# Latent attention: values as weights, probabilities moving, even and odd key blocks in two column tiles

## The diff under test

It applies to latent attention alone (`diff` false). The outputs are made the other way round: the values of a key block (128 × 64) are the weights and the turned probabilities (128 × 128) are moved, so the result is the output with its 64 columns on partitions. Even key blocks go to partitions 0 to 63 of `o_ps` and odd ones to 64 to 127, which are two column tiles of TensorE. A narrow tile with one key block gets a product against zeros (`nothing`) for its odd half. VectorE copies both tiles' results to `oT` (`copy_o`). TensorE turns them back (`outs`, two transposes), VectorE adds the even and the odd half (`sum_out`) and then scales as before. The turned-back results need a place in `tp`, so its two banks are now handed out in rotation over five uses, "out", "front", "back", "turn", "narrow". `outs` of n − 2 stands after the wide scores of n + 1. Cut to its core:

```diff
-    FRONT, BACK = BANKS - 1, 0
+    USES = ("front", "back", "turn", "narrow") if diff else ("out", "front", "back", "turn", "narrow")
+    BEFORE = BANKS - 1
+
+    def bank(n, use):
+        return (len(USES) * n + USES.index(use)) % BANKS
...
-                def copied(n, use):
-
-                    if n < 0:
-                        return (k_copied, 3) if use == 3 else None
+                def taken(g):
+
+                    if g < 0:
+                        return (k_copied, 3) if g == -1 else None
+                    n, use = g // len(USES), USES[g % len(USES)]
                     what, part, ahead = turned(n)
-                    if use != 2:
-                        return t_copied, 3 * n + min(use, 2) + 1
+                    if use == "out":
+                        return (out_taken, n - 1) if n >= 2 else taken(g - BANKS)
+                    if use != "turn":
+                        return t_copied, 3 * n + ("front", "back", "narrow").index(use) + 1
                     if ahead < HEADS:
                         return k_copied if what == "k" else q_copied, 2 * ahead + part + 1
-                    return copied(n, use - BANKS)
+                    return taken(g - BANKS)
...
                 def outputs(n, part, js, at):
 
                     last_j = tiles_of(n)[part]
+                    if not diff:
+                        for j in js:
+                            mm = nc.tensor.matmul(o_ps[j % 2 * dv:(j % 2 + 1) * dv, 1 - part, 0:P], vs[:, n // PAIRS % 2, j, :],
+                                                  aT[:, at + j, :], start=(j < 2), stop=(j + 2 > last_j))
+                        if last_j == 0:
+                            mm = nc.tensor.matmul(o_ps[dv:2 * dv, 1 - part, 0:P], nothing[:, :], aT[:, at, :], start=True, stop=True)
+                        return mm
...
+                def outs(n, at):
+
+                    pe.wait_ge(o_copied, n + 1)
+                    transposes(at, [oT[:, part, :] for part in range(2)], out_ready)
+
...
                     if n + 1 < N:
                         scores(n + 1, (0, 1) if diff else (0,))
+                    if n > 1 and not diff:
+                        bank_free(n, "out")
+                        outs(n - 2, bank(n, "out"))
...
                     if n > 0:
-                        pe.wait_ge(o_done, n)
+                        pe.wait_ge(o_done if diff else o_copied, n)
                     pe.wait_ge(t_copied, 3 * n + 1)
                     outputs(n, 0, range(4), B0)
...
+                if not diff:
+                    bank_free(N, "out")
+                    outs(N - 2, bank(N, "out"))
                 narrow_outputs(N - 1)
-                keep_warm(nc, K, spare, 3)
+                if not diff:
+                    outs(N - 1, bank(N, "front"))
+                    pe.wait_ge(out_taken, N - 1)
...
+                def copy_o(n):
+                    dve.wait_ge(o_ready, n + 1)
+                    dve.tensor_copy(oT[:, :, :], o_ps[:, :, 0:P]).then_inc(o_copied, 1)
+
+                def sum_out(n, at):
+
+                    dve.wait_ge(out_ready, n + 1)
+                    if n > 1:
+                        dve.wait_ge(o_done, n - 1)
+                    dve.reduce_sum(o_sum[:, n % 2, :, :], tp[:, at, 0:2, :].rearrange("p t (h d) -> p t d h", h=2), axis=AX.X).then_inc(out_taken, 1)
...
-                    dve.wait_ge(o_ready, n + 1)
-                    dve.tensor_tensor(pair(o_sb[:, h % 2, :, :], n), o_ps[:, :, 0:dv],
+                    dve.wait_ge(out_taken, n + 1)
+                    dve.tensor_tensor(pair(o_sb[:, h % 2, :, :], n), o_sum[:, n % 2, :, :],
                                       r.unsqueeze(2).to_broadcast([P, 2, dv]), ALU.mult).then_inc(o_done, 1)
...
                     if n + 1 < N:
                         maxima(n + 1, 0)
+                    if not diff and n > 1:
+                        sum_out(n - 2, bank(n, "out"))
                     if not diff and n > 0:
-                        scaled_out(n - 1)
+                        copy_o(n - 1)
                     if n + 1 < N:
                         maxima(n + 1, 1)
+                    if not diff and n > 1:
+                        inverse_totals(n - 2)
+                        scaled_out(n - 2)
```

More of the change, by code:

```diff
@@ L745, in bank_free, with turn @@
                 def bank_free(n, use):
-                    what = copied(n, use - BANKS) if use >= BANKS else copied(n - 1, use + 4 - BANKS)
+                    what = taken(len(USES) * n + USES.index(use) - BANKS)
                     if what is not None:
                         pe.wait_ge(*what)
-                def turn(what, part, h):
+                def turn(at, what, part, h):
                     if what == "k":
                         pe.wait_ge(k_in, 16 * h + 16)
-                        transposes(FRONT if h > 1 or part else BACK, [ks[:, 4 * part + t, :] for t in range(4)], k_ready)
+                        transposes(at, [ks[:, 4 * part + t, :] for t in range(4)], k_ready)
@@ L755, in turn @@
                     else:
                         pe.wait_ge(q_in, 16 * h + 16)
-                        transposes(FRONT, [qs[:, 4 * part + t, :] for t in range(4)], q_ready)
+                        transposes(at, [qs[:, 4 * part + t, :] for t in range(4)], q_ready)
                 def scores(n, parts):
@@ L813, in _ @@
                         scores(n + 1, (0, 1) if diff else (0,))
+                    if n > 1 and not diff:
+                        bank_free(n, "out")
+                        outs(n - 2, bank(n, "out"))
                     a_wait(n, 0)
-                    bank_free(n, 0)
-                    transposes(FRONT, blocks(n, 0, range(4)), t_ready)
+                    bank_free(n, "front")
+                    transposes(bank(n, "front"), blocks(n, 0, range(4)), t_ready)
                     if n > 0:
@@ L820, in _ @@
                         scores(n + 1, (1,))
-                    bank_free(n, 1)
-                    transposes(BACK, blocks(n, 0, range(4, TILES - i)), t_ready)
+                    bank_free(n, "back")
+                    transposes(bank(n, "back"), blocks(n, 0, range(4, TILES - i)), t_ready)
                     if i == 0:
@@ L830, in _ @@
                     if ahead < HEADS:
-                        bank_free(n, 2)
-                        turn(what, part, ahead)
+                        bank_free(n, "turn")
+                        turn(bank(n, "turn"), what, part, ahead)
                     pe.wait_ge(t_copied, 3 * n + 2)
@@ L835, in _ @@
                     a_wait(n, 1)
-                    bank_free(n, 3)
-                    transposes(BACK, blocks(n, 1, range(i + 1)), t_ready)
+                    bank_free(n, "narrow")
+                    transposes(bank(n, "narrow"), blocks(n, 1, range(i + 1)), t_ready)
+                if not diff:
+                    bank_free(N, "out")
+                    outs(N - 2, bank(N, "out"))
                 narrow_outputs(N - 1)
-                keep_warm(nc, K, spare, 3)
+                if not diff:
+                    outs(N - 1, bank(N, "front"))
+                    pe.wait_ge(out_taken, N - 1)
+                keep_warm(nc, K, tp[:, bank(N, USES[0]), :, :].rearrange("p a b -> p (a b)"), 3)
             @block.scalar
@@ L845, in _, with copy_k, copy_t @@
                     act.copy(maskr[:, :], mask).then_inc(masks_ready, 1)
-                def copy_k(bank, part, h):
+                def copy_k(at, part, h):
                     act.wait_ge(k_ready, 2 * h + part + 1)
                     act.copy(kT[h % 2][:, part * HALF:(part + 1) * HALF].rearrange("p (n c) -> p n c", n=4),
[L850 to L854, removed]
+                             tp[0:dq, at, :, :]).then_inc(k_copied, 1)
+                def copy_t(n, use, at, count):
+                    act.wait_ge(t_ready, 3 * n + ("front", "back", "narrow").index(use) + 1)
+                    act.copy(aT[:, at:at + count, :], tp[:, bank(n, use), 0:count, :]).then_inc(t_copied, 1)
                 def exp(n, part, mp):
@@ L891, in _ @@
                     if what == "k" and h < HEADS:
-                        copy_k(FRONT, part, h)
-                    copy_t(n, 2, BACK, SM, i + 1)
+                        copy_k(bank(n, "turn"), part, h)
+                    copy_t(n, "narrow", SM, i + 1)
                     if ahead:
```

32 lines of the change are left out of this document (19 added, 13 removed).

## The program it belongs to

```python
q = (rms_norm(q_lat, q_norm_w) @ w_uq).reshape(b, s, 8, 64 + 32)
kv = (rms_norm(kv_lat, kv_norm_w) @ w_ukv).reshape(b, s, 8, 64 + 64)
...
sc = (einsum('bqhd,bkhd->bhqk', qn, k_nope) + einsum('bqhd,bkd->bhqk', qp, k_pe)) * scale
mask = key_chunk[None, :] <= q_chunk[:, None]      # chunks of 64 positions
p = softmax(where(mask, sc, -inf))
out = einsum('bhqk,bkhe->bqhe', p, v)               # v has 64 columns a head
```

## Baseline

| | us |
|---|---|
| median of 3 runs | 3720.62 |
| lowest, highest | 3716.13, 3721.69 |
| the profiled execution's own time | 3721.43 |
| its span | 3719.6 |
| TensorE busy (matmul) over the span | 3511.4 (94%) |
| VectorE busy | 2318.2 (62%) |
| ScalarE busy | 1875.1 (50%) |
| granted clock of TensorE, mean | 0.977 of 2.4 GHz |

### Its profile

How to read it: one execution, slowest core, us unless ns; L and a number is a source line. 1 busy time by engine, 2 the same in 40 slices (tenths; PEclk the granted TensorE clock), 3 DMA queues, 4 the chain that set the end, 5 groups by cost and what they waited for, 6 DMA issues and landing times. The chain is left out here.

```text
span 3719.6 us, 53269 instructions
## 1 busy us (share of the span) xinstructions
PE 3511.4 (94%) x18029; PEld 2721.4 (73%) x18029; DVE 2318.2 (62%) x3670; ACT 1875.1 (50%) x3151; POOL 445.3 (12%) x499
## 2 busy tenths in 40 slices
PE   8998889899999979998999999999998989999988
PEld 7885558588888735686888886678886767788766
DVE  3226777699898846647998885852235745403376
ACT  3115652288888710115888875331356623215574
POOL 0000002021111130001111111300001200000032
PEclk9999999899999989998999999999999999999999
DMA  6532225299999875445999997542322243323232
GB/s 245 218 139 90 69 81 182 106 391 381 376 375 375 322 286 209 158 161 214 383 377 378 375 369 284 195 185 85 111 71 87 99 143 140 133 88 102 67 107 80
DMA packets 413215, 766.13 MB, mean 206 GB/s; under 512 B 107609, under 2 KB 162545, under 8 KB 411000
## 3 DMA queue, kind: packets, MB, share of 16 engines
q1 hardware_dynamic: 390008, 711.93, 53.6%
q0 software_dynamic: 22752, 50.93, 3.7%
q10 hardware_dynamic: 288, 1.05, 0.1%
HBM read 643.00 MB, written 152.72 MB: 214 GB/s over the span
## 5 line engine op out<-in xcount | busy, mean ns | idle before, releaser
L249 DVE TENSOR_TENSOR experts_gate_lo<-weights_gate,experts_gate_hi 128x1024 fp32r<-128x1024 f32 x256 | 303.0, 1221 | 88.0 <-ACT experts_gate_hi L245 87.5
L245 ACT CAST experts_gate_hi<-weights_gate 128x1024 fp32r<-128x1024 f32 x256 | 257.8, 1056 | 135.1 <-DMA weights_gate<-in_moe_w_gate_dram 100.0
L249 DVE TENSOR_TENSOR experts_down_lo<-weights_down,experts_down_hi 128x1024 fp32r<-128x1024 f32 x256 | 296.2, 1219 | 26.5 <-ACT experts_down_hi L245 26.5
L249 DVE TENSOR_TENSOR experts_up_lo<-weights_up,experts_up_hi 128x1024 fp32r<-128x1024 f32 x256 | 296.0, 1219 | 0.3
L314 PE MATMUL project_acc<-project_wh,project_hh 128*128 128x512 f32 (+2 forms) x768 | 287.1, 374 | 0.0
L316 PE MATMUL project_acc<-project_wh,project_hl 128*128 128x512 f32 (+2 forms) x768 | 283.1, 369 | 0.0
L315 PE MATMUL project_acc<-project_wl,project_hh 128*128 128x512 f32 (+2 forms) x768 | 282.9, 368 | 0.0
L245 ACT CAST experts_up_hi<-weights_up 128x1024 fp32r<-128x1024 f32 x256 | 257.9, 1057 | 14.7 <-DMA weights_up<-in_moe_w_up_dram 11.6
L245 ACT CAST experts_down_hi<-weights_down 128x1024 fp32r<-128x1024 f32 x256 | 254.8, 1053 | 9.2 <-DMA weights_down<-in_moe_w_down_dram 9.2
L2657 ACT COPY project_row<-project_acc 128x512 f32<-128x512 f32 (+2 forms) x96 | 51.8, 540 | 365.8 <-PE project_acc L316 365.8
L314 PE MATMUL experts_gp<-experts_gate_hi,experts_xh 128*128 128x512 f32 x512 | 202.0, 395 | 13.4 <-DVE experts_xl L249 13.1
(11 more groups left out here) (532 smaller groups left out, 8287.6 us busy)
## 6 DMA issues: line engine op xcount, KB each, us to landing
weights_gate<-in_moe_w_gate_dram SPq DMA_DIRECT2D x256, 512.0 KB, 12.1
weights_up<-in_moe_w_up_dram SPq DMA_DIRECT2D x256, 512.0 KB, 13.4
weights_down<-in_moe_w_down_dram SPq DMA_DIRECT2D x256, 512.0 KB, 11.6
scratch_y<-qkv_zero SPq DMA_DIRECT2D x48, 512.0 KB, 4.6
pool_shared<-in_ada_w_dram SPq DMA_DIRECT2D x16, 1536.0 KB, 6.9
scratch_proj<-project_row SPq DMA_DIRECT2D x64, 256.0 KB, 2.0
head_store<-in_attn_w_qkv_dram SPq DMA_DIRECT2D x48, 256.0 KB, 3.9
scratch_qkv<-qkv_row SPq DMA_DIRECT2D x48, 256.0 KB, 2.0
```

The costliest lines, as they stand in the source:

```text
L245: return act.copy(hi, src)
L249: return dve.tensor_tensor(lo, src, hi.bitcast(F32), ALU.subtract)
```

## Measured

New time over old: 1.0055, so slower.

The changed kernel took 3740.28 us (median of 4 runs, 3735.40 to 3741.74) against 3721.15 us for the kernel before, run beside it on the same chip. The ratio is 1.0055, with a 95% interval from 1.0043 to 1.0067: about 20 us slower. The forecast was 3745 us, in a range of 3712 to 3764.

The account below looks back on a forecast made before the run. TensorE's instruction stream was taken to bound both latent-attention stages; 5.8 − 1.5 + 12.9 + 4.2 + 2.0 = +23.4 us on 3721.43 us gave 3744.8, kept as 3745, range 3712 to 3764.

Parts of the forecast that it names:

- the switches decide the sign: Output groups: 12 column-tile entries and exits a head at 0.29 us outweigh the 3.12 us gain, +5.8 us in all.
- hidden switches: Rival: going into and out of column tiles is hidden on TensorE, kernel gets faster, net −15 us to 3706; chance 0.13.
- half price: Rival: the column-tile switch costs 0.15 us, only entry or only exit, giving 3722 us, no change; chance 0.10.
- The sign of being wrong: Forecast is wrong if output groups of 4 take under 0.6 us, or waits behind VectorE stand in every iteration.
- Pairs overlap: TensorE's output products: both column tiles work at once, two products costing two slots of 0.107 us.
- no overlap: Rival: the column tiles don't overlap here, operands in another layout than L3097's, giving 3800 us; chance 0.03.
- The two transposes, +12.9: Each n gains two full-width transposes of the sums on TensorE at 0.11 us each, +12.9 us.
- The wait behind VectorE, +4.2: Iteration ahead of a new head: TensorE waits 0.5 us for VectorE's copy; 0.3 more each, 14 times, +4.2 us.
- The rival of the strided sum, 0.84 us: Rival: VectorE's sum takes 0.84 us and holds up the back transposes, 15 us in all, 3760 us; chance 0.12.
- The tail, +1.0 a stage: End of each stage: copy, transposes, sum, reciprocal and multiply stand behind the last outputs, +1.0 us per stage, 2.0 in all.
- The −1.5 for the last five n: Last five n of each stage: front and back outputs touch, 10 switches worth 2.9 us fall away, half taken, −1.5 us.
- The gain of 3.12 us a head: Output products in paired column tiles take 4.28 us a head against 7.40, before the price of switches.

Follow-up runs that it names:

- The experiment with the turn ahead: Changed kernel with the turn of k or q ahead of the front outputs, so front and back outputs touch: 3721.11 us, ratio 1.001.
- the first grouped order: Changed kernel with front, back and narrow outputs of one n side by side, narrow blocks turned ahead of back ones, `outs` of n − 1: 3725.26 us, ratio 1.0019.

## Review

### Why the prediction was right, and where it was not

- **TensorE bounds, and the switches decide the sign: right.** Groups of 4, 3, 2 and 1 cost nearly what was forecast: 0.73, 0.73, 0.51 and 0.51 with entry and exit (0.59 + 0.09 + 0.05 for the four), against 0.72, 0.72, 0.50, 0.50. The 0.01 is the slot, which the forecast took at 0.107 though the earlier trace rows have 0.11 (2842.05 to 2842.16), as the new rows do; it makes the groups +7.7 us and not +5.8. The experiment with the turn ahead gives 0.28 a switch. Neither *hidden switches* nor *half price* is left.
- **The sign of being wrong was set wrongly.** "Groups of 4 under 0.6 us", start to start, is what the trace shows (0.59), and the 0.72 "start to start" it does not show. The forecast's own terms give 0.43 + 0.05 + 0.10 = 0.58 start to start, as the 0.09 of the entry lies ahead of a group and 0.05 behind the next start. So the price was right and this sign, read as it stands, would have condemned it. Each stage also grew by 8 us and not by 11 to 13.
- **Pairs overlap: right.** The starts stand in pairs in the new rows too; *no overlap* falls.
- **The two transposes, +12.9: right in size** (0.22 a pair), and the doubling shows a limit that the sum did not have: in one iteration of four they are hidden by the wait for VectorE. The prediction counted them in full there and the wait in full beside them.
- **The wait behind VectorE, +4.2: this step was mis-sized.** The chain of maximum, sum and copy was laid end to end, 0.45 us for the sum and for the copy, and so ended at T0 + 2.32, with TensorE released at 2.37. In the trace the front outputs start at T0 + 2.15, as the operations start 0.33 apart. The kernel before had shown such starts in the same iteration, where the maximum of the earlier trace rows is recorded until 2765.68:

```profile
2765.61 0.28 DVE L961 TENSOR_TENSOR mla_o<-mla_o_ps,mla_ratio 128x128 f32<-128x128 f32 x1
```

The Trainium skill (VectorE: DVE Perf Modes, Two Vector instructions with no wait between them) says that a held instruction starts only when every earlier one on VectorE has finished, and that an instruction whose input or output starts in another group of 32 partitions than those before it is held. All of these start at partition 0; by this rule none is held, and the trace agrees. What TensorE has to do up to there is 1.95 (with the entry of the front outputs): two intervals are longer than elsewhere, mask to the single transpose 0.23 in place of 0.15, and that to the front outputs 0.34 in place of 0.22. So it waits 0.20. Before, it waited 0.17, and the four front outputs behind the wait took 0.94 (2765.94 to 2766.88) in place of 0.84, 0.27 in all; in the changed kernel they take 0.58 as elsewhere. So the wait costs 0.07 us less than before each time, −1 us in the program instead of +4.2.
- **The rival of the strided sum, 0.84 us: wrong.** It takes 0.41, as the nearest row said, and twice the sum costs 0.46 us a head.
- **The tail, +1.0 a stage: right** (2.52 against 1.53).
- **The −1.5 for the last five n:** no run tests it alone. In n = 28 front and back outputs touch and take 1.33 us (2819.60 to 2820.93), where the same eight products take 1.03 with the turn ahead of them: the wait for ScalarE's copy is there, and in that n it takes about the whole switch back.
- **The gain of 3.12 us a head: right to 0.1, but as one sum of two terms.** The forecast compared the old groups with column-tile rows, and so never needed the price of the exchange itself. When an expectation did need it (the kernel without column tiles), it was taken as nothing, and it is 0.6 us a head.

With the groups and the wait as measured the sum is 7.7 − 1.5 + 12.9 − 1 + 2.0 = +20.1; the span gave +18.4 and the medians +19. The forecast of +23.4 was thus high by the wait, and low by the groups, and a part of its closeness is that these two offset each other. Of the rest, n mod 4 = 2 grew by 0.22 us instead of 0.33 (wide scores to wide scores, 5.46 to 5.68), since TensorE there already stood idle before the wide scores, for VectorE's copy of q, and a part of the new work fell into that. The Trainium skill (TensorEngine Tiling (Array Packing), Performance Considerations) recommends this exchange with column tiles for a moving side of 64 columns or fewer. By that rule the kernel had to become faster; here it did not while the tiles were entered 12 times a head, and did once they were entered 4 times and the sum had room. What the same page says under Key Properties, that a change of mode drains the engine, was the sentence that counted.

One thing stays open: what sets the 0.11 us between the instructions of a full-width group. It is the same with 64 and with 128 columns moved, so the moved columns alone do not set it; the load of 128 columns of weights (192 ns in the median) may, but no run varied the weights alone at full width.

### What to carry over

Column tiles double the rate of small products, but each entry with its exit costs about 0.3 us here, the worth of nearly three slots: collect the products into long groups first, and count the switches, not the products. When a group is made by moving steps together, look at which bank each moved step takes and who has to empty it: the first grouped order gave back its gain in a wait of 0.33 us for a sum, and one move of two transposes won it back.

### What the runs showed of the hardware that was not expected

- VectorE operations that wait for nothing start closer than their recorded lengths: 0.33 us apart at 0.41 to 0.42 recorded (128 partitions × 256 elements). Chains of short ones are over-counted by a quarter if the lengths are added.
- A wait can swallow work added ahead of it: the way from `outs` to the front outputs is 2.14 to 2.16 us with full-width products, with column tiles, and with two more transposes in it. Doubling one cost then shows less than its price, and the head's length tells where.
- With 128 columns of weights, fp32 instructions of a group start 0.11 us apart whether 64 or 128 columns are moved (seven in 0.78 us both times). Only the first of a group of 64 moved columns is followed sooner, after 0.06.
